# Modulating the next chunk of x ahead of copying this chunk's keys and values out of PSUM, in the setup of a hybrid attention layer

## What was changed

In the loop over the chunks, the modulation of a chunk becomes a function on ScalarE and on VectorE. Chunk 0 is modulated ahead of the loop. In the loop, chunk c + 1 is modulated first, and then the values (ScalarE) and keys (VectorE) of chunk c are copied out of PSUM. TensorE's, the DMA queues' and GpSimd's programs are the same as before.

```diff
@@ setup_act @@
-                for c in range(8):
+
+                def modulate(c):
                     act.wait_ge(S['tr'], 2 * c + 2)
                     for dc in range(4, 8):
                         ins = act.activation(out=chunk(c, dc), in_=psA_b[:, dc * 512:(dc + 1) * 512],
                                              func=AF.Identity, bias=shf[:, dc:dc + 1], scale=s1p[:, dc:dc + 1])
                     ins.then_inc(S['ua'], 1)
+
+                modulate(0)
+                for c in range(8):
+                    if c < 7:
+                        modulate(c + 1)
                     act.wait_ge(S['vp'], c + 1)
                     act.copy(out=dap(VA, c * 4 * 130, [[RING * 130, 128], [130, 4], [1, 128]]),
                              in_=dap(psB, 512, [[1536, 128], [128, 4], [1, 128]])).then_inc(S['vd'], 1)
```

## What the kernel has to compute

```python
mod = jax.nn.silu(c) @ w_ada + b_ada
shift, scale, gate = jnp.split(mod, 3, axis=-1)
u = x * (1.0 + scale[:, None]) + shift[:, None]
proj = u @ w_in
qa, ka, va, ga, qb, kb, vb, gb = jnp.split(proj, SPLIT_OFFSETS, axis=-1)
oa = window_gqa(qa, ka, va, sink, rel_bias) * jax.nn.silu(ga)
ob = diff_attention(qb, kb, vb, lq1, lk1, lq2, lk2, subln_w, rel_bias, lambda_init) * jax.nn.silu(gb)
h = jnp.concatenate([oa, ob], axis=-1) @ w_out
return layer_norm(ALPHA * x + gate[:, None] * h, ln_g, ln_b)
```

## Baseline

| what | value |
|---|---|
| profiled execution, its own time | 3097.15 us |
| its span, first to last instruction, core 1 | 3095.2 us |
| TensorE / ScalarE / VectorE busy, share of the span | 91% / 77% / 41% |
| mean granted TensorE clock of core 1, 1.00 being full speed | 0.982 |
| 110 to 120 us: TensorE busy, ScalarE busy, granted clock | 7.54 us, 3.28 us, 0.84 |
| 120 to 130 us: the same | 7.54 us, 3.28 us, 0.84 |
| 130 to 140 us: the same | 7.54 us, 3.28 us, 0.84 |
| first matmul of the main part | 153.10 us |
| last wait of the chain in the setup: TensorE starts keys of chunk 7 | 146.78 us |

### One profiled run, no edit

One profiled execution on the slowest core, in us unless ns is written; L12 is line 12 of the kernel. 1 busy time (PEld: TensorE's weight loads), 2 busy tenths in 40 slices (PEclk: granted clock), 3 DMA queues, 4 the chain that ended last, 5 costly groups with the idle time before them and its releaser, 6 DMA issues.

```text
span 3095.2 us, 77627 instructions; the slowest of 8 cores (3086.2 to 3095.2 us)
## 1 busy us (share of the span) xinstructions
PE 2816.1 (91%) x30672; PEld 1758.9 (57%) x30672; DVE 1258.8 (41%) x2378; ACT 2385.1 (77%) x2407; POOL 288.6 (9%) x336
## 2 busy tenths in 40 slices
PE   6789998999999999889999999999999999889994
PEld 1555655656555656556655666655666565555552
DVE  0224535344453534544445443255222443243444
ACT  1378888888878888778877888877888888868882
POOL 3010010000110001210011010111000000020001
PEclk9889999999999999999999999999999999999998
DMA  9574233214252222423244342435432132232222
GB/s 229 135 156 100 80 79 100 60 51 107 65 123 66 86 65 58 125 97 119 100 130 140 112 126 96 141 121 146 116 114 51 64 98 69 74 139 71 71 73 89
DMA packets 119799, 312.70 MB, mean 101 GB/s; under 512 B 42772, under 2 KB 68756, under 8 KB 97944
## 3 DMA queue, kind: packets, MB, share of 16 engines
q1 hardware_dynamic: 69656, 268.93, 24.7%
q0 software_dynamic: 49792, 38.81, 9.6%
HBM read 283.58 MB, written 62.92 MB: 112 GB/s over the span
## 4 chain that ended last, share of the span: by engine, by line
PE 72%; ACT 11%; issue 8%; DVE 4%; DMA 4%; SPq 0%; POOL 0%; ACTq 0%; DVEq 0%; POOLq 0%
PE ps_psB L1107 26%; PE ps_psA L1070 16%; PE ps_psC L1141 9%; ACT sb_PT L1227 7%; PE ps_psC L1150 6%; PE ps_psC L1178 5%; PE ps_psC L697 5%; ACT sb_PT L1225 2%; DMA sb_XC<-xp 1%; DMA sb_WA<-w_ada 1%; DVE sb_PT L1333 1%; DMA sb_WX<-w_in 1%; PE ps_psC L1159 1%; DMA utp<-sb_WA 1%; PE ps_psB L1093 1%
## 5 line engine op out<-in xcount | busy, mean ns | idle before, releaser
L1107 PE MATMUL ps_psB<-sb_VA,sb_PT 128*128 128x129 bf16 x16384 | 1111.5, 221 | 4.3 <-DVE sb_OAg L1357 3.0
L1107 PEld LDWEIGHTS ps_psB<-sb_VA,sb_PT 128*128 128x128 bf16 x16384 | 936.9, 98 | 284.5 <-issue 275.8
L1225 ACT ACTIVATE sb_PT<-ps_psA,sb_cfar 128x1024 bf16<-128x1024 f32 x640 | 714.2, 1116 | 254.5 <-PE ps_psA L1070 252.4
L1070 PE MATMUL ps_psA<-sb_QT,sb_KT 64*128 64x512 bf16 x4096 | 705.9, 383 | 113.4 <-ACT sb_PT L1227 94.8
L1227 ACT ACTIVATE sb_PT<-ps_psA,sb_cfar 128x1024 bf16<-128x1024 f32 x640 | 711.8, 1112 | 0.0
L1225 ACT ACTIVATE sb_PT<-ps_psA,sb_farS 128x1024 bf16<-128x1024 f32 x384 | 428.7, 1116 | 155.3 <-PE ps_psA L1070 155.0
L1070 PEld LDWEIGHTS ps_psA<-sb_QT,sb_KT 64*128 64x128 bf16 x4096 | 201.8, 93 | 550.7 <-issue 488.9
L1227 ACT ACTIVATE sb_PT<-ps_psA,sb_farS 128x1024 bf16<-128x1024 f32 x384 | 426.6, 1111 | 0.0
L1150 PE MATMUL ps_psC<-sb_UR,sb_WX 128*128 128x512 bf16 (+1 forms) x880 | 217.1, 377 | 20.5 <-DMA sb_WX<-w_in 10.1
L1178 PE MATMUL ps_psC<-sb_WX,sb_OTL 128*128 128x512 bf16 x768 | 191.6, 381 | 17.4 <-DMA sb_OTL<-ot 9.2
L1141 PE MATMUL ps_psC<-sb_UR,sb_Wqg 128*128 128x512 bf16 x752 | 194.4, 384 | 9.6 <-DVE sb_QT L1272 8.4
(11 more groups left out here) (126 smaller groups left out, 2048.4 us busy)
## 6 DMA issues: line engine op xcount, KB each, us to landing
sb_UR<-uts SPq DMA_DIRECT2D x89, 1024.0 KB, 4.9
sb_UR<-utp SPq DMA_DIRECT2D x46, 1024.0 KB, 5.0
sb_XBF<-xs POOLq DMA_DIRECT2D x16, 1024.0 KB, 13.0
uts<-sb_UR SPq DMA_DIRECT2D x16, 1024.0 KB, 8.8
sb_ZA<-xp SPq DMA_DIRECT2D x32, 512.0 KB, 5.8
yp<-sb_ZA SPq DMA_DIRECT2D x32, 512.0 KB, 2.7
sb_WA<-w_ada SPq DMA_DIRECT2D x8, 1536.0 KB, 18.0
ot<-sb_OS SPq DMA_DIRECT2D x96, 128.0 KB, 1.7
```

Source lines behind the costliest of these rows:

```text
L1070: ins = pe.matmul(out=psA[:, x * 1024 + m * 512:x * 1024 + (m + 1) * 512], lhsT=KT[m * 64:(m + 1) * 64, pos * 128:(pos + 1) * 128], rhs=QT ...
L1107: ins = pe.matmul(out=psB[:, o:o + 129], lhsT=PT[n % 2][:, c0:c0 + 128], rhs=VA[:, pos * 130:pos * 130 + 129], start=(st.first and x == 0 ...
L1225: act.activation(out=PT[n % 2][:, 0:1024], in_=psA[:, 0:1024], func=AF.Exp, bias=bias).then_inc(S['xa'], 1)
```

## On the chip

Run time went down by 0.63%.

The changed kernel took 3078.32 us (median of five runs, 3074.47 to 3078.83). The ratio to the kernel before, over undisturbed runs, is 0.9937 with a 95% interval of 0.9919 to 0.9955, which is 19.5 us of 3097 us, inside 2%. In some executions, among them by their length those of 3178.15, 3265.87 and 3315.38 us of the five on record for the kernel before, the cores of one die or of both run at a lower granted clock whatever the kernel, so the ratios leave these out, and a second measure, the mean span per die, takes only dies whose median clock was 0.982 or more.

What follows compares the result with a forecast made beforehand. Between about 90 and 150 us, a loop of waits between TensorE and ScalarE was the limit. Idle time of 15.7 us plus up to about 6 us of clock gave 16 to 22 us off: 3078 us, range 3070 to 3090 us.

Steps and rivals of the forecast that it cites:

- The mechanism: In the setup, modulation of chunk c + 1, 2.80 us, moves under keys and values of chunk c, 1.73 + 1.80 us.
- a setup without a gap: In the setup, TensorE should run without a gap, losing the 0.96 and 1.50 us waits before each chunk's transposes.
- Idle time: Ahead of setup transposes: chunk 2 starts 3.4 us earlier, chunks 3 to 7 save 5 x 2.46 us, 15.7 us in all.
- Clock: TensorE in the setup, no longer stopping, regains clock on transposes and keys: up to about 6 us more over five chunks.
- What arrives at the end: From setup to main part: only the last transposes' shift, 16 to 22 us, arrives, since WX waits for the stores.
- The way to a slower kernel: Over the main part, a granted clock lower by 0.015 costs about 33 us against 19 us gained, some 3110 us.

## Review

### Why the prediction was right in its time, and where its steps missed

The forecast was 3078 us, from 16 to 22 us off the time; measured were 3078.32 us and 19.5 us. The mechanism held, one step failed (a setup without a gap), and that the time was met within 1 us is luck: one term came out below the forecast, one above it, and the kernel before, which it is taken from, varies by more than that (3089 to 3098 us in one set of runs).

**The main cause.** The time fell by 19.5 us because TensorE no longer waits, chunk by chunk, for the other two engines in the setup. Before, ScalarE and VectorE each copied this chunk's keys or values out of PSUM and only then modulated the next chunk, and TensorE could not transpose on until that was done. With the order turned round, the modulation runs under the keys and values. From the first transposes to the end of the last, TensorE's idle time fell from 20.7 to 6.4 us (means of 8 cores), its busy time for the same matmuls from 49.4 to 43.1 us, and the last transposes ended 21.1 us earlier. With ScalarE's order alone changed they ended 13.8 us earlier and the mean span of the cores fell by 11.2 us (the time by 9.9 us, ratio 0.9968), where the whole change brought 18.1 us; with VectorE's alone changed the time did not fall (ratio 1.0003). These shifts are read against one profiled execution of the kernel before that was itself some 4 us long, so they can be up to 4 us larger than what the timed runs show.

The Trainium skill, "PSUM — Partial Sum Buffer", section "Engine vs sequencer instructions", says that the queues of ScalarE and VectorE are strictly first in, first out. The traces agree: with ScalarE's old order its modulation started 0.48 us after the copy of the values had started (123.92 and 124.40 us on core 1 of the kernel before), although the transposes that it reads had ended at 120.3 us.

**Idle time.** The forecast had 15.7 us: the 3.4 us ahead of chunk 2 and 2.46 us for each of five chunks. Those waits went entirely, but the idle time fell by 14.3 us only, since the step "TensorE should then run the setup without a gap" failed: new waits for the loads of x came to 2.2 us on average and 3.5 us on core 4. TensorE had caught up with the loads. On core 4 the load of chunk 6 was issued at 84.45 us and landed 22.27 us later, with the 16 DMA engines busy all the while (busy share 1.07 and 1.06 from 80 to 90 and from 90 to 100 us), and TensorE stood ready for it at 103.88 us, 19.4 us after the issue; in the kernel before, core 1, its transposes came 31.2 us after the issue. The wait for x of chunk 1, which was there before, stayed at 4.1 us (4.8 us before). With half of x loaded for the last three chunks the new waits were gone. What they cost in time is open: a run with all of x loaded, with only the main part held back, had 0.4 us of them and the same time as the run with half of x (3064.0 and 3064.4 us, mean span of the cores). The forecast counted the waits that were there and did not ask what stood behind them.

**Clock.** The forecast allowed up to 6 us for a TensorE that is not stopped any more, though its own two terms, 0.8 us for the transposes and as much for the keys over five chunks, make 8 us. Measured were 6.3 us, the fall of the busy time, slightly above the cap; that the missing pauses caused it is argued, not tested by itself. On core 1 of the kernel before, three windows in a row stood at 0.84 with 7.54 of 10 us busy; after the change, core 4 had 1.00 for 20 us, and fell to 0.84 in the window in which it stood 3.09 us for x. The Trainium skill, "TensorE: Matmul & The Clock Gate", section "Wait — 56ns, not 53.3ns?", gives 215.7 ns from start to start for 512 columns at 2.4 GHz and 426.7 ns at 1.2 GHz. The traces agree: eight matmuls for the keys took 1.73 us, 216 ns each, and in slow stretches of the kernel before their weight loads stood 0.43 us apart.

**What arrives at the end.** The forecast said that the shift of the last transposes arrives and the larger shift of the main part's start does not, since the main part soon waits for WX, and WX waits for the stores. This step held, and it is the one that two runs tested. In the profiles the last transposes moved by 21.1 us, the main part's first matmul by 26.4 us, and the first WX matmul by 21.0 us; the wait just ahead of it grew from 12.2 to 14.5 us. When the values of the last chunk were computed eight times over, so that the main part began 8.0 us later while the stores did not wait, the kernel was no slower than the changed one (mean span of the cores 3064.0 against 3068.9 us). When the stores waited too, it took 3082.8 us by the same measure, 18.8 us more, and the first WX matmul was 19.3 us later. Over seven profiles of these kernels, span less first WX matmul stays within about 4 us (2892.5 to 2896.7 us), while span less main part's start varies by 11 us (2934.5 to 2945.9 us); a second profile with ScalarE's order alone changed, four cores of which had a mean clock of 0.975 to 0.976, has 2899.5 and 2948.6 us. Two details: in the kernel before, the chain went on from the modulation of chunk 7 to the last store (146.50 us), not through the keys of chunk 7 (146.78 us); and in the changed kernel SyncE's issuing of the stores lies between the last transposes and the last store, 7.1 us on core 4 (115.96 to 123.05 us).

**The way to a slower kernel.** A granted clock lower by 0.015 over the main part did not come: 0.984 and 0.985 by die after, 0.983 and 0.982 before.

### What to carry to other kernels

When an engine has two duties in a software pipeline, one that lets the producer go on and one that only empties a result, issue the first ahead of the second, and move all engines that hold the same producer: one alone can be worth nothing, as the wait passes to the other. Then follow the time that was won to the next thing that is waited for by the main part (here a store, then a load, 60 us in all), since only what reaches it reaches the end. And look at what the faster stage will now outrun; here it was the loads of x, which brought 2.2 us of new waits.

### What the runs showed of the hardware that was not expected

The lower clock and the pauses mostly went together. On the 8 cores of the kernel before, 29 of the 40 windows of 10 us from 90 to 140 us show a granted clock of 0.83 or 0.84; in the changed kernel 21 of the 24 windows from 80 to 110 us show 1.00. With ScalarE alone reordered TensorE still stood about 1 us a chunk, and yet on six cores all windows from 90 to 130 us show 1.00. The busy time of a window does not settle its clock: with 7.54 of 10 us busy, core 1 of the kernel before had 0.84 from 110 to 120 us and core 5 had 1.00, and with ScalarE alone reordered cores 0 and 1 had 0.81 with 9.35 us busy. Which of the two, the pauses or the clock, led the other is not shown. From the first to the last transposes the same matmuls took 49.4 us of busy time before, 45.7 us with ScalarE alone reordered, and 43.1 us after the whole change.

Issuing eight stores from SyncE takes time that can count. In the run with the stores held back the first three took 1.78 us to issue and the other five 6.34 us (core 4), 1024 KB each, and the end of the setup block waited for them, so that TensorE stood 8.91 us ahead of the main part's first matmul, which started 0.44 us after the last was issued.
